# Moving the recurrence of three prompt tiles beside the expert retrieval, and summing 30 of 128 retrieval slots off TensorE

## The diff under test

Only the meta tile and the first prompt tile (`FT = 1`) stay in the second phase. The inputs of the recurrence of tiles 1 to 3, and the keys, queries and values of the prompt, are written to DRAM there. In the third phase the recurrence of tile t+1 runs beside the slots of tile t, in 43 numbered steps (`recur`), one a slot from slot 8 on; its inputs are read back just before, and the attention's inputs after it. Attention of tile t+1 begins at slot 52. The value pages of the sample tokens are no longer scaled by ScalarE and summed by GpSimd: TensorE multiplies each page with a single column of weights (4 matmuls a page), in the gaps of prompt tile 0 and of the stretch behind it, and all updates of the sample states fall there too. In the retrieval 30 of 128 slots of a tile (slots 9, 13, ..., 125) do not go to TensorE: ScalarE scales the 128 x 1024 block of V, GpSimd adds it to a running sum in SBUF, and VectorE adds that sum once a tile. The diff, cut to its core:

```diff
+FT = 1
...
-        tiles = [(0, NMETA, (2, 4, 8))] + [(NMETA + P * t, P, (2, 4, 8, 16, 32)) for t in range(NT)]
+        tiles = [(0, NMETA, (2, 4, 8))] + [(NMETA + P * t, P, (2, 4, 8, 16, 32)) for t in range(FT)]
...
+            n_spill = 0
+            for u in range(FT, NT):
+                at = slice(NMETA + P * u, NMETA + P * u + P)
+                part = lambda a: m.d_in[u, :, a, :].rearrange("p (i t) -> p i t", i=HP)
+                for a, src in enumerate((m.ar[:, :, 0, at], m.ar[:, :, 1, at], m.bt[:, :, at], m.kt[:, :, at], m.vT[:, :, at])):
+                    sp.dma_start(part(a), src).then_inc(s_spill, 16)
+                sp.dma_start(m.d_sg[u], m.sg[:, at]).then_inc(s_spill, 16)
+                sp.dma_start(m.d_q[u], m.qT[:, :, P * u:P * u + P]).then_inc(s_spill, 16)
+                n_spill += 7
+            sp.dma_start(m.d_kT, m.kT[:, :, :]).then_inc(s_spill, 16)
+            sp.dma_start(m.d_v.rearrange("t p n -> p t n"), m.vtok[:, 0:NT, :]).then_inc(s_spill, 16)
+            sp.dma_start(m.d_vm, m.vmeta[:, :]).then_inc(s_spill, 16)
+            n_spill += 3
...
+            sp.wait_ge(s_spill, 16 * n_spill)
...
+                    pages(PAGES_AT["scores"])
                 for l in range(len(levels)):
...
+                    if ti and l < len(levels) - 1:
+                        state_products(2 * l)
...
+                    if ti and l < len(levels) - 1:
+                        state_products(2 * l + 1)
...
+            def pages(n):
+
+                for p in itertools.islice(pages_left, n):
+                    b, g = divmod(p, NPG)
+                    pe.wait_ge(s_kv[p % VR], KEYS_DONE + 16 * (p // VR + 1))
                     for h in range(NH):
...
-                          skip_group_check=True).then_inc(s_summed, 1)
-
+                        mm = pe.matmul(ps[:, 1, h * NB + b:h * NB + b + 1], vring[:, p % VR, h * DV:(h + 1) * DV], attB[:, g, b, h:h + 1],
...
+        by_pool = lambda j: j < SLOTS * NT and j % SLOTS >= 8 and j % 4 == 1
+        pool_before = [0]
+        for j in range(SLOTS * NT + PKH):
+            pool_before.append(pool_before[-1] + by_pool(j))
+        PT_SLOTS = pool_before[SLOTS]
+        pe_before = lambda j: j - pool_before[j]
+        first_pool = lambda j: by_pool(j) and pool_before[j] % PT_SLOTS == 0
...
-        def schedule(eng_gather, eng_finish, eng_attend, eng_head, eng_prep):
+        PREP_AT = (83, 85, 88, 91, 94, 97, 99, 101, 104, 107, 110, 113)
+        LAST_PREP_AT = (31, 35, 43, 47, 51, 55, 59, 63, 67, 71, 75, 79)
+        R0, ATTEND_AT = 8, 52
...
+                        a, odd = divmod(at - ATTEND_AT, 2)
+                        if 0 <= a < 16 and not odd:
+                            eng_attend(t + 1, a + 3)
+                    stages = PREP_AT if t + 1 < NT else LAST_PREP_AT
+                    if at in stages:
+                        eng_prep(t + 1, stages.index(at))
+
+                for at in range(SLOTS):
+                    g = at // G
+                    if t == NT - 1 and at == 28 * G:
                         eng_head(NT, 1, 0)
-                    eng_gather(t, g // GPP, g % GPP)
-                    if t and g < 3:
-                        eng_finish(t - 1, g)
-                    if t + 1 < NT:
-                        eng_attend(t + 1, g)
-                    at = g if t + 1 < NT else g + 8
-                    if at in PREP_AT:
-                        eng_prep(t + 1, PREP_AT.index(at))
+                    if late:
+                        if t + 1 < NT:
+                            eng_recur(t + 1, at - R0)
+                        beside(at - 1)
...
                 n = rows_of(t)
+                if t < NT:
+                    sp.wait_ge(s_q, 2 * t)
+                    sp.dma_start(zin, m.d_in[t].rearrange("p a n -> p (a n)")).then_inc(z_in, 16)
+                    sp.dma_start(zsg, m.d_sg[t]).then_inc(z_in, 16)
                 sp.wait_ge(s_sp, t)
                 if t >= 2:
...
+                    sp.dma_start(qT1[:, :, :], m.d_q[t]).then_inc(z_att, 16)
+                    sp.dma_start(m.vtok[:, 0:t + 1, :], m.d_v[0:t + 1].rearrange("t p n -> p t n")).then_inc(z_att, 16)
+                    sp.dma_start(m.vtok[0:NMETA, NT, :], m.d_vm).then_inc(z_att, 16)
+                if t == NT - 1:
+                    sp.wait_ge(z_dve, n_dve("S", NT - FT - 1, 1))
+                    sp.dma_start(io["wkv_p_out"], St[:, 9 % 3, :, :]).then_inc(z_out, 16)
...
-            def group(g, index):
-                for j in range(G * g, G * g + G):
-                    if j >= R:
-                        pool.wait_ge(s_free, j - R + 1)
-                    row("peer_uv", ring[:, j % R, :], index(j), s_row[j % R])
+            def slot(j, at):
+                i = j - R
+                if i >= 0 and by_pool(i):
+                    pool.wait_ge(s_scl, pool_before[i + 1])
+                    if not first_pool(i):
+                        n = pool_before[i] - pool_before[i] // PT_SLOTS - 1
+                        if n:
+                            pool.wait_ge(s_padd, n)
+                        pool.tensor_tensor(accP[:, :], accP[:, :], Vr[:, i % R, :], ALU.add).then_inc(s_padd, 1)
+                        pool.wait_ge(s_padd, n + 1)
+                elif i >= 0:
+                    pool.wait_ge(s_free, pe_before(i + 1))
+                row("peer_uv", ring[:, j % R, :], at, s_row[j % R])
+
+            def recur(u, r):
+                if r != 4:
+                    return
+                v = u - FT
+                pool.wait_ge(z_dve, n_dve("Am", v, 3))
+                both = lambda a: a.rearrange("p q i t -> p (q i) t")
+                wide8 = lambda n: c(n).unsqueeze(1).broadcast_to([P, 8, CH])
+                pool.tensor_tensor(both(XT), zmsk[:, :, 0, :], wide8("firstT"), ALU.mult).then_inc(z_pool, 1)
+                pool.wait_ge(z_pool, n_pool("g", v))
+                pool.tensor_tensor(both(XT), both(XT), wide8("diag64"), ALU.add).then_inc(z_pool, 1)
 
...
+                for at in range(SLOTS):
+                    if at % TOPK == 0:
+                        pool.wait_ge(s_idx, PKH * t + at // TOPK + 1)
+                    if t + 1 < NT:
+                        recur(t + 1, at - R0 - R)
+                    slot(SLOTS * t + at, idx[:, t % 2, at:at + 1])
...
+            def gather(t, at):
                 acc = ps[:, 4 + 2 * (t % 2):6 + 2 * (t % 2), :]
...
-
-            schedule(gather, finish, attend, head, prep)
+                j = SLOTS * t + at
+                if by_pool(j):
+                    return
+                pe.wait_ge(s_dg, pe_before(j + 1))
+                pe.wait_ge(s_row[j % R], 16 * (j // R + 1))
+                for a in range(2):
+                    mm = pe.matmul(acc[:, a, :], dg[:, pe_before(j) % DG, :], Vr[:, j % R, a * 512:(a + 1) * 512],
+                                   start=(at == 0), stop=(at == SLOTS - 1), skip_group_check=True)
+                mm.then_inc(s_free, 1)
...
+            def recur(u, r):
+                v, B = u - FT, spare(u)
+                if r == 0:
+                    pe.wait_ge(z_in, 32 * (v + 1))
+                    pe.wait_ge(s_scc, 4 * u)
+                    if u >= 2:
+                        pe.wait_ge(s_y, u - 1)
...
+                l, step = divmod(r - 4, 4)
+                if 0 <= l < NLV and step == 0:
+                    pe.wait_ge(z_dve, n_dve("X", v, l))
+                    if l == 0:
+                        pe.wait_ge(z_dve, n_dve("Am", v, 3))
+                    for q in range(2):
+                        for i in range(HP):
+                            for t in CHUNKS:
+                                mm = pe.matmul(ps[t, 2, (4 * q + i) * CH:(4 * q + i + 1) * CH], zmsk[t, 4 * q + i, 0, :], X[t, q, i, :],
+                                               start=True, stop=True)
+                    mm.then_inc(z_pe, 1)
...
+            def gather(t, at):
+                if at % TOPK == 0:
+                    act.wait_ge(s_gate, PKH * t + at // TOPK + 1)
...
+                if by_pool(j):
+                    if first_pool(j) and t:
+                        act.wait_ge(s_res, t)
+                    to = accP[:, :] if first_pool(j) else Vr[:, j % R, :]
+                    act.activation(to, Vr[:, j % R, :], ACT.Copy, scale=wgt[:, col]).then_inc(s_scl, 1)
+                    return
+                n = pe_before(j)
+                if n >= DG:
+                    act.wait_ge(s_free, n - DG + 1)
+                act.activation(dg[:, n % DG, :], c("ident"), ACT.Copy, scale=wgt[:, col]).then_inc(s_dg, 1)
...
+                if which and n == P:
+                    link(dve.scalar_tensor_tensor(x, xin_, ALPHA, accP[:, :], ALU.mult, ALU.add))
                 for a in range(2):
                     cs = slice(a * 512, (a + 1) * 512)
-                    last = dve.scalar_tensor_tensor(x[:, cs], xin_[:, cs], ALPHA, add[:, a, :], ALU.mult, ALU.add, accum_out=v(a))
...
+            def recur(u, r):
```

(47 more changed lines are left out.)

756 lines of the change are left out of this document (487 added, 269 removed).

## What the kernel has to compute

```python
cols = x @ w_in
rw_out, S = rwkv7_group(cols[:, :RW_COLS], ...)     # 8 heads x 64, delta-rule state, token by token
o = diff_attention(cols[:, RW_COLS:], ...)          # 4 heads, two softmaxes, keys and values also paged
x = layer_norm(alpha * x + concat(rw_out, o) @ w_out)
# PEER: per token 8 heads x 16 experts out of 128*128
q = x @ wq; s = q . subkeys; top 16 of 128 twice, top 16 of the 256 sums -> idx, gate
act = gelu(sum_d U[idx] * x)                        # one dot product per expert
y = sum_e (gate * act)[e] * V[idx[e]]               # weighted sum of 128 rows per token
x = layer_norm(alpha * x + y)

def wkv_step(S, r, w, k, v, kk, a):                 # the recurrence, per head
    sa = S @ -kk
    S = S * w + outer(sa, kk * a) + outer(v, k)
    return S, S @ r
```

## Where the time went without the edit

| | before |
|---|---|
| median of 3 runs | 1993.86 us |
| the profiled execution, time | 1989.54 us |
| its span | 1987.4 us |
| PE busy (TensorE matmul) | 1680.9 us (85%) |
| DVE busy (VectorE) | 1408.4 us (71%) |
| ACT busy (ScalarE) | 816.3 us (41%) |
| POOL busy (GpSimd) | 938.9 us (47%) |
| DMA | 620.76 MB, mean 312 GB/s |
| indirect row fetches of the retrieval | 512, median 10.1 us from issue to landing |

### Its profile

How to read it: one execution, slowest core, us unless ns; L and a number is a source line. 1 busy time by engine, 2 the same in 40 slices (tenths; PEclk the granted TensorE clock), 3 DMA queues, 4 the chain that set the end, 5 groups by cost and what they waited for, 6 DMA issues and landing times.

```text
span 1987.4 us, 24191 instructions
## 1 busy us (share of the span) xinstructions
PE 1680.9 (85%) x8090; PEld 871.3 (44%) x8090; DVE 1408.4 (71%) x3119; ACT 816.3 (41%) x2304; POOL 938.9 (47%) x825
## 2 busy tenths in 40 slices
PE   8996866776777888998889999789899978999776
PEld 5862326555544333463334445334444433345331
DVE  2778734655676878767877786887778687785766
ACT  0121223434223555444455544454555444443442
POOL 3888625666403444444434444444443444434541
PEclk9998977889878899999899999889999999988988
DMA  7553221222156999999999999999999999998996
GB/s 259 163 190 122 70 85 54 82 67 76 44 216 270 402 421 419 406 405 405 410 420 400 396 405 414 417 410 399 381 422 418 396 421 410 421 396 314 422 401 264
DMA packets 103337, 620.76 MB, mean 312 GB/s; under 512 B 12100, under 2 KB 15556, under 8 KB 36272
## 3 DMA queue, kind: packets, MB, share of 16 engines
q0 software_dynamic: 85792, 580.97, 73.3%
q1 hardware_dynamic: 17424, 38.27, 5.4%
HBM read 613.53 MB, written 5.59 MB: 312 GB/s over the span
## 4 chain that ended last, share of the span: by engine, by line
PE 31%; DMA 18%; DVE 15%; ACT 3%; issue 3%; POOL 0%; POOLq 0%; ACTq 0%; DVEq 0%
PE ps L1744 22%; DMA p_ring<-in_peer_uv_dram,p_idx 17%; DVE p_ring L1981 6%; PE ps L1691 4%; PE ps L1667 2%; PE ps L1637 1%; ACT p_dg L1860 1%; DVE share L1900 1%; DMA p_ring<-in_peer_uv_dram,p_idr 1%; ACT L1854 1%; ACT p_wgt L1856 1%; PE ps L1639 1%; DVE share L1885 1%; DVE p_junk L1889 1%; DVE share L1904 1%
## 5 line engine op out<-in xcount | busy, mean ns | idle before, releaser
L1744 PE MATMUL ps<-p_ring,p_dg 128*128 128x512 f32 x2048 | 984.1, 634 | 152.5 <-ACT p_dg L1860 145.2
L1577 POOL DMA_INDIRECT p_ring<-in_peer_uv_dram,p_idx x512 | 594.1, 1160 | 811.7 <-PE ps L1744 699.6
L1981 DVE CUSTOM_DVE_ANT_0 p_ring<-p_ring,share 128x1024 f32<-128x1024 f32 x512 | 616.4, 1225 | 288.0 <-DMA p_ring<-in_peer_uv_dram,p_idx 283.2
L1744 PEld LDWEIGHTS ps<-p_ring,p_dg 128*128 128x128 f32 x2048 | 400.8, 202 | 698.6 <-issue 443.4
L1854 ACT ACTIVATE p_gel<-p_dot 128x1 f32<-128x1 f32 x512 | 103.2, 202 | 592.3 <-DVE p_dot L1981 591.2
L1860 ACT ACTIVATE p_dg<-table_long,p_wgt 128x128 f32<-128x128 f32 x512 | 205.7, 402 | 16.7
L1856 ACT ACTIVATE p_wgt<-p_gel,p_gate 128x1 f32<-128x1 f32 x512 | 150.8, 295 | 16.6
L274 PE MATMUL ps<-xT,w_ring 128*128 128x268 f32 x448 | 103.5, 394 | 9.4 <-DMA xT<-in_xT_dram 6.8
L299 PE MATMUL ps<-w_ring,xT 128*128 128x512 f32 (+1 forms) x224 | 104.3, 622 | 5.4 <-ACT kv L401 5.4
L1142 POOL TENSOR_TENSOR w_out<-w_out,share 128x512 f32<-128x512 f32 x56 | 71.7, 1280 | 64.0 <-ACT share L1039 62.9
L274 PEld LDWEIGHTS ps<-xT,w_ring 128*128 128x128 f32 x448 | 86.2, 193 | 26.8 <-issue 6.7
(11 more groups left out here) (401 smaller groups left out, 1913.5 us busy)
## 6 DMA issues: line engine op xcount, KB each, us to landing
w_ring<-in_w_in_dram SPq DMA_DIRECT2D x5, 2048.0 KB, 10.0
p_ring<-in_peer_uv_dram,p_idx POOLq DMA_INDIRECT x512, 10.1
w_out<-in_w_out_dram SPq DMA_DIRECT2D x2, 2048.0 KB, 10.7
wq<-in_pk_wq_dram SPq DMA_DIRECT2D x1, 4096.0 KB, 13.9
xT<-in_xT_dram SPq DMA_DIRECT2D x4, 536.0 KB, 6.6
kv<-in_w_in_dram SPq DMA_DIRECT2D x1, 2048.0 KB, 12.4
w_out<-q_rows POOLq DMA_DIRECT2D x8, 256.0 KB, 3.5
share<-in_x_tok_dram SPq DMA_DIRECT2D x4, 512.0 KB
```

Of the source, the lines that this page charges most:

```text
L1577: pool.indirect_dma_start(out=dst, out_offset=None, in_=io[table], in_offset=bass.IndirectOffsetOnAxis(ap=at, axis=0)).then_inc(s_to, 16)
L1744: mm = pe.matmul(acc[:, a, :], dg[:, j % DG, :], Vr[:, j % R, a * 512:(a + 1) * 512], start=(at == 0), stop=(at == SLOTS - 1), skip_group_ ...
L1981: dve.tensor_tensor_reduce(Ur[:, r, :], Ur[:, r, :], x, 1.0, 0.0, ALU.mult, ALU.add, dot[:, j % RC:j % RC + 1]).then_inc(s_dot, 1)
```

## Measured

Run time went up by 5.2%.

The changed kernel took 2096.9 us, the median of 4 runs (2089.7 to 2102.86 us), against 1994.82 us before. The ratio is 1.0518 with a 95% interval of 1.0476 to 1.0561: 5.2% slower, where 5% faster was forecast.

The account below looks back on a forecast made before the run. The prediction took a TensorE-VectorE chain to bound the first stage and transfers the retrieval. From 1994 us it took 177 and added 40, 25 and 10: 1892 us, stated as 1890 us, range 1845 to 1950 us.

Parts of the forecast that it names:

- the first stage saves 177 us and gives 40 us back: Before the retrieval: removing three tiles of recurrence saves 177 us; value pages and crowded sample states return 40 us.
- the 59 us a tile: First stage: time of one tile's recurrence chain between TensorE and VectorE, read from WT copies at 348.5 to 525.5 us.
- the value pages: First stage: 64 pages through TensorE, 0.124 us per weight load or matmul, about 64 us, half in idle gaps.
- the retrieval only pays 25 us of reads and 10 us of stalls: Retrieval: about 10 MB read back at 407 GB/s adds 25 us, stalls of the ring 10 us.
- so it stays under the DMA: Retrieval: TensorE loses 58 us a tile and gains about 45 us of recurrence, so transfers remain the bound.
- GpSimd's sums stay below 75% of its time: Retrieval: 29 sums of twice 1.28 us add 74 us a tile to GpSimd, which stays below 75% busy.
- the step that the forecast named, at 10 us: Retrieval: each GpSimd sum delays the next fetch, and stalls of the ring add 10 us.
- The rival that was named: Retrieval: in-order waits and GpSimd's sums empty the seven-deep ring; three-tile slots take 3.1 us, adding 190 us; chance 0.08.

## Afterwards

### Why the prediction was wrong

**The main cause.** The work that was put beside the retrieval was not hidden by it. The retrieval grew by 180 us (from 1367.4 to 1547.7 us) while the stage ahead of it shrank by only 75 us. It had been taken for bound by its transfers alone, with free time on TensorE and VectorE. With both the recurrence and GpSimd's sums taken out of the retrieval the kernel took 1.0087 times the kernel before in place of 1.0518, so 86 of the 103 us lost are the two together. The recurrence alone, in a kernel without the sums, cost 87 us for three tiles (1.0524 with it, 1.0087 without). The sums on GpSimd, which free TensorE of 30 slots in 128, were to make room for it, and they gave nothing: 2092.53 us without them, 2096.90 us with them.

How the recurrence costs its 87 us is shown in part. TensorE is 81 us busier with it (1768.3 and 1686.9 us), nearly the same number, which would fit a TensorE without any room. But with half of TensorE's products of V left out, the kernel without sums gained 85 us and the kernel before the change 26 us: TensorE's time makes up 85 - 26 = 59 us of the difference between these two, and a retrieval 125 us longer stays with TensorE busy 1040.6 of 1462.1 us. What stays is made up of the new places of the attention, the reads, waits of one engine for another in the common order and a lower granted clock; how much of the recurrence's 87 us is TensorE's time and how much is waits stays open.

**The forecast that the first stage saves 177 us and gives 40 us back.** If the 59 us a tile hold, which no run took by itself, 177 - 75 = 102 us came back in place of 40: the first dot product moved from 620.0 to 545.0 us. The mis-sized term is the value pages. They were priced at 0.124 us for each of 512 matmuls (the profile counts two for one product), 64 us together, half of it in gaps. They took 85.1 us of a TensorE that with them was busy 173.6 of 180 us; the last 128 took 0.209 us each, at the lower clock (0.50) from 480 us on, with VectorE and ScalarE idle there. With 288 of these 512 matmuls left out, 48 us of work, the first dot product came 37.4 us earlier. At that share all 512 cost about 66 us, an estimate, in place of the 32 us that the forecast counted; what brought back the other 36 us was not parted.

**The forecast that the retrieval only pays 25 us of reads and 10 us of stalls.** This step failed. Its reasoning was that TensorE loses 58 us and gains 45 us a tile "so it stays under the DMA". The 45 us were not too low: the recurrence made TensorE 81/3 = 27 us a tile busier. What failed is that it would be hidden. TensorE, busy 230 of 250 us before, was a limit already, since leaving out half of its products of V made the kernel before 26 us faster. And the mean over a tile says nothing of the stretches where attention, projection and slots meet: there the transfers fell to 349 GB/s, with TensorE 90 to 95% busy, even with the sums and the recurrence both taken out. The busy share alone does not decide it either: with the old places of the attention TensorE was 97% busy from 1100 to 1200 us and the transfers ran at 415 GB/s. That the attention now runs one step every two slots and the projection starts at slot 83, to make room for the recurrence, cost 1.4% (29 us) by itself: with neither sums nor recurrence the kernel took 1971.07 us with the old places (0.9943 of the kernel before on that chip) and 2004.80 us with the new ones (1.0087). With the new places VectorE waited 42.0 us for scores that TensorE had not yet made, with the old ones 15.8 us, and 1.1 us in the kernel before. The reads of about 10 MB may have been sized about right, but their timing costs as well: with neither sums nor recurrence and the old places the retrieval was 48 us longer than before the change, and some 25 us of them are two waits of TensorE for these reads.

**The forecast that GpSimd's sums stay below 75% of its time and hardly matter.** GpSimd was indeed busy 56% of the span, and that was the wrong thing to ask. While it adds, VectorE's operations with two inputs in SBUF, and its casts, stand still until the sum ends, unless they were under way before: a cast of 181 ns took 2.85 us and ended 0.06 us after the sum, 37 dot products ended 1.08 to 1.11 us after a sum, and the dot product's mean rose from 1225 to 1365 ns. With sums of 64 columns in place of 1024, everything else alike, the kernel took 2012.42 us in place of 2096.90 us (1.0105 and 1.0518 of the kernel before). So the length of the sums cost 82 us and the relief of TensorE brought 83 us. How much of the 82 us is this hold, and how much the fetches that GpSimd cannot issue while it adds (the step that the forecast named, at 10 us), no run parts; GpSimd has 12% of the chain that ended last with the long sums, 4% with the short ones. The Trainium skill's "SBUF — State Buffer", section "SBUF: two separate sides", says that VectorE and GpSimd share one pair of ports as an exclusive lock, and that the one that comes second is blocked for the other's whole instruction; by that rule the trace agrees, cast and sum ending 0.06 us apart, and sums of 2.50 us and more standing where a dot product was under way first. The same section of the Trainium skill counts a VectorE operation among those that need the lock when it runs in a two-port mode, or when it has two inputs in SBUF and the GpSimd operation reads SBUF, and the searches agree: two products of 256 elements rose from 425 and 424 to 673 and 601 ns, a reduction of the same block stayed at 420 ns.

**The rival that was named** (slots of three tiles at 3.1 us, 2045 us in the end, at a chance of 0.08) named in-order waits and GpSimd's sums, the right two places, and even its time was too low. Part of it is borne out: with half of TensorE's products of V left out, the kernel without sums gained 4.3% and still needed 1462.1 us for the retrieval, while the kernel before with the same cut needed 1337.2 us, 125 us less. If the costs add up across kernels, the closer spacing of the attention accounts for 38 of these (the retrieval took 1453.1 us with it and 1415.0 us without, both with neither sums nor recurrence) and the reads for about 25 us, an estimate from 10 MB at 407 GB/s. The rest, about 60 us, would be what the recurrence's steps still cost, through waits in the common order, through what they take of TensorE, or through the lower granted clock of that kernel; which of these was not tried.

**The sum as the runs give it**, in us of about 1990: -75 (first stage), +87 (recurrence), +29 (spacing), -83 and +82 (sums: relief and length), and +63 for what stays when neither part is there and the old places are kept (that kernel was 12 us faster than the one before, and -12 is -75 and +63; in the profiled executions it is 48 us, some 25 of them the two waits for the reads, and the cause of the remainder is not shown). Together they make +103, measured +102. That agreement is no check: each term is the step from one kernel to the next, so they must add up, and in another order the terms differ. Beside the sums the recurrence cost 35 us in place of 87.

### What to carry to other kernels

Where the transfers read 1.00 and an engine is 92% busy beside them, treat both as the limit: price added work on that engine in full until a run shows that it is hidden, and look at the stretches where its work piles up, not at the mean. Leaving out half of that engine's work is a cheap way to learn how much of a limit it is (26 us here). Before work goes to GpSimd to relieve another engine, ask what VectorE does meanwhile: what counted here is the length of each GpSimd operation, not GpSimd's busy share. And when one task is inserted into a common in-order schedule, the others move closer together, and that has a price of its own (29 us here): look at how far a consumer stands behind its producer.

### What the runs showed of the hardware

- A GpSimd addition of 128 x 1024 float32 takes 2.35 us and up, and a cast or two-input operation of VectorE that it holds ends only after it, casts 0.04 to 0.06 us and dot products 1.08 to 1.11 us behind it: single dot products of 1.22 us were recorded at up to 4.06 us. A dot product that was under way first kept its time, and the sum was recorded with 2.50 to 3.31 us. Maxima, index searches and reductions kept their times beside it (294, 285 and 420 ns before; 293, 285 and 420 ns after).
- Products of a 128 x 128 float32 block with one column cost as much as the load of the block (from 270 to 545 us their weight loads were busy 85.2 us, their matmuls 85.1 us): 0.209 us for each recorded matmul, two of them a product, 128 in a row with TensorE read as fully busy. The granted clock was at its lower level (0.50, 1.2 GHz) from 480 to 500 us and stayed there to 520 us.
- Halving the wide products of V lowered the granted clock of the span from 0.908 to 0.793 in the kernel after without sums, and from 0.918 to 0.828 in the kernel before.
